# A hybrid decoder block: places for the last V chunks, and the order of the last job's branch sums

**Profile.** One profiled execution on the slowest core, in us unless ns is written; L12 is line 12 of the kernel. 1 busy time (PEld: TensorE's weight loads), 2 busy tenths in 40 slices (PEclk: granted clock), 3 DMA queues, 4 the chain that ended last, 5 costly groups with the idle time before them and its releaser, 6 DMA issues.

```text
span 1818.7 us, 38814 instructions; the slowest of 8 cores (1801.2 to 1818.7 us)
## 1 busy us (share of the span) xinstructions
PE 1678.2 (92%) x14192; PEld 741.9 (41%) x14192; DVE 529.8 (29%) x790; ACT 1397.7 (77%) x1681; POOL 403.0 (22%) x557
## 2 busy tenths in 40 slices
PE   3699999999999989999999999999999999999996
PEld 1344444443444334334333334344333344344435
DVE  2356766655000020223213223123124031222312
ACT  1456666544333699999999999999999999999990
POOL 2223332223443130012111112121002021122322
PEclk9899999999999899999999999999999999999998
DMA  9744656324664384476678575687437385777794
GB/s 199 204 142 146 168 151 162 102 83 82 119 116 95 100 178 123 116 146 119 162 176 141 138 159 123 162 166 145 120 91 148 107 165 155 143 158 133 161 193 89
DMA packets 264629, 253.89 MB, mean 140 GB/s; under 512 B 132896, under 2 KB 223136, under 8 KB 264320
## 3 DMA queue, kind: packets, MB, share of 16 engines
q0 software_dynamic: 138800, 94.14, 30.8%
q1 hardware_dynamic: 124928, 156.98, 30.0%
q10 hardware_dynamic: 720, 0.29, 0.1%
HBM read 241.13 MB, written 42.21 MB: 156 GB/s over the span
## 4 chain that ended last, share of the span: by engine, by line
PE 54%; ACT 27%; issue 12%; DMA 5%; DVE 1%; ACTq 0%; POOL 0%; POOLq 0%; DVEq 0%; SPq 0%
PE ps L83 23%; ACT b_LW L1422 18%; PE b_Z L1085 9%; PE b_Z L1159 6%; ACT b_LW L1415 6%; PE b_Z L1119 4%; PE b_Z L1179 3%; PE b_Z L1170 3%; DMA xs<-hT 3%; PE psr L83 1%; PE b_Z L1128 1%; PE b_Z L1090 1%; DMA b_V<-v_d 1%; DMA Wk<-w_in 1%; PE lg L339 1%
## 5 line engine op out<-in xcount | busy, mean ns | idle before, releaser
L1415 ACT ACTIVATE b_LW<-b_Z 128x1024 bf16<-128x1024 f32 (+1 forms) x592 | 542.0, 987 | 33.7 <-PE b_Z L1085 16.5
L1422 ACT ACTIVATE b_LW<-b_Z 128x1024 bf16<-128x1024 f32 (+1 forms) x592 | 522.0, 975 | 13.8 <-PE b_Z L1128 13.5
L1085 PE MATMUL b_Z<-b_QT,b_KT 64*128 64x256 bf16 (+1 forms) x4736 | 411.9, 270 | 66.3 <-ACT b_LW L1415 32.9
L1085 PEld LDWEIGHTS b_Z<-b_QT,b_KT 64*128 64x128 bf16 x4736 | 161.3, 94 | 352.2 <-issue 342.9
L1128 PE MATMUL b_Z<-b_LW,b_cb 128*128 128x512 bf16 (+1 forms) x1184 | 293.8, 371 | 0.0
L1345 DVE CAST b_CS<-b_Z 128x512 bf16<-128x512 f32 (+1 forms) x127 | 79.2, 624 | 448.3 <-PE b_Z L1119 448.3
L83 PE MATMUL ps<-xwo,wt 128*128 128x512 bf16 x896 | 197.9, 381 | 4.3 <-ACT fo L693 3.6
L1021 POOL TENSOR_TENSOR f_mg<-f_m 128x512 bf16<-128x512 f32 (+1 forms) x40 | 41.9, 1047 | 599.6 <-DVE f_m L1312 598.7
L1159 PE MATMUL b_Z<-b_LW,b_V 128*64 128x256 bf16 (+1 forms) x2368 | 162.3, 281 | 8.4 <-DMA b_V<-v_d 6.5
L1128 PEld LDWEIGHTS b_Z<-b_LW,b_cb 128*128 128x128 bf16 x1184 | 92.0, 98 | 126.7 <-issue 59.4
L1347 DVE TENSOR_TENSOR b_CS<-b_Z,b_base 128x512 bf16<-128x512 f32 x152 | 105.0, 691 | 126.5 <-PE b_Z L1119 126.5
(11 more groups left out here) (103 smaller groups left out, 1433.4 us busy)
## 6 DMA issues: line engine op xcount, KB each, us to landing
b_KT<-kt_d SPq DMA_DIRECT2D x138, 512.0 KB, 4.8
b_V<-v_d SPq DMA_DIRECT2D x69, 512.0 KB, 6.2
xs<-hT SPq DMA_DIRECT2D x15, 2048.0 KB, 12.0
f_wr<-w_br POOLq DMA_DIRECT2D x37, 256.0 KB, 7.6
v_d<-vo POOLq DMA_DIRECT2D x65, 128.0 KB, 2.9
kt_d<-kto POOLq DMA_DIRECT2D x64, 128.0 KB, 2.0
g_d<-fo POOLq DMA_DIRECT2D x64, 128.0 KB, 2.1
f_wr<-w_out POOLq DMA_DIRECT2D x32, 256.0 KB, 7.3
```

What stands on the lines that cost most here:

```text
L1085: ins = e.matmul(z[:, c0 + lo:c0 + 256], lhsT=KT[rh * 64:(rh + 1) * 64, sl, pp * 512 + j * 128:pp * 512 + (j + 1) * 128], rhs=QT[rh * 64:( ...
L1415: e.activation(out=cols(LW[:, s % RS, x * 1024:(x + 1) * 1024], 2, half), in_=cols(first_pass_bank(x), 2, half), func=AF.Softplus).then_in ...
L1422: e.activation(out=cols(LW[:, s % RS, x * 1024:(x + 1) * 1024], 2, half), in_=cols(second_pass_banks(s)[:, x * 1024:(x + 1) * 1024], 2, ha ...
```

**Timings so far.**

- median of three runs: 1820.72 us
- span of the profiled execution, slowest core: 1818.7 us
- spans of the 8 cores: 1801.2 to 1818.7 us
- PE busy: 1678.2 us (92%)
- ACT busy: 1397.7 us (77%)
- DVE busy: 529.8 us (29%)
- POOL busy: 403.0 us (22%)
- DMA moved: 253.89 MB, mean 140 GB/s

**Computes.**

```python
w = jnp.where(visible, jnp.exp(jax.nn.log_sigmoid(z) + later), 0.0)   # stick-breaking weights
oa = jnp.einsum('bhqk,bhkd->bhqd', w.astype(v.dtype), v, ...)          # the V products
...
branches = jnp.stack([oa * jax.nn.silu(za), ob * jax.nn.silu(zb)], axis=2)
y = jnp.einsum('blgc,gcd->blgd', branches, w_branch)
g = jax.nn.sigmoid(gates.reshape(b, lp, N_BRANCH, D_MODEL))
merged = jnp.sum(g * y, axis=2)
return x + jnp.einsum('bld,de->ble', merged, w_out)
```

**Change tried.** The last batch has 21 steps, so six V chunks. The first three keep their places in `V`; the other three go to two parts of `mg` and one of `brA`, which have no reader then. Their loads no longer wait for V products but for the last filler tile, and they share one semaphore. In the last job the four second-branch products of each of the first six `y` tiles are issued ahead of the wait for the first branch, and the first-branch products are added to them later.

```diff
+        def v_of(c):
+            i = c - batches[-1]["c0"] - NV
+            if i < 0:
+                return V[:, c % NV, :]
+            return mg[:, i * 2048:(i + 1) * 2048] if i < 2 else brA[:, 0, :]
...
             load_za(7)
-            for c in range(batches[-1]["c0"], batches[-1]["c1"]):
+            for c in range(batches[-1]["c0"], batches[-1]["c0"] + NV):
                 load_v(c)
+            e.wait_ge(ev_rdy, NIT)
+            for c in range(batches[-1]["c0"] + NV, batches[-1]["c1"]):
+                ch = chunks[c]
+                e.dma_start(out=v_of(c)[:, 0:ch["m"] * 512].rearrange("p (j c) -> p j c", c=512),
+                            in_=vsrc[:, ch["lo"]:ch["lo"] + ch["m"], :]).then_inc(ld_vl, 16)
...
-                if s == chunks[stp["chunk"]]["s0"]:
-                    e.wait_ge(ld_v[sl], 16 * (stp["chunk"] // NV + 1))
+                if s == chunks[c]["s0"]:
+                    if c < batches[-1]["c0"] + NV:
+                        e.wait_ge(ld_v[c % NV], 16 * (c // NV + 1))
+                    else:
+                        e.wait_ge(ld_vl, 16 * (batches[-1]["c1"] - batches[-1]["c0"] - NV))
...
             bank_of = [0, 1, 2, 3, 6, 7]
+            e.wait_ge(ev_rdy, NIT)
+            e.wait_ge(brb_rdy, jobs[-1]["tq"] + 1)
+            for k in range(6):
+                if k < NWR:
+                    e.wait_ge(ld_wr[(NTILE + k) % NWR], 16 * ((NTILE + k) // NWR + 1))
+                else:
+                    e.wait_ge(ld_wl, 16 * 11)
+                branch_sum(Z[:, bank_of[k] * 512:(bank_of[k] + 1) * 512], last_w(k), tiles[NTILE + k], 1, True)
             for k in range(16):
...
-                if k == 0:
-                    e.wait_ge(ev_rdy, NIT)
-                if k < NWR:
-                    e.wait_ge(ld_wr[(NTILE + k) % NWR], 16 * ((NTILE + k) // NWR + 1))
-                else:
-                    e.wait_ge(ld_wl, 16 * 11)
                 job_here(tl)
                 if k >= 6:
                     e.wait_ge(ev_rdy, NIT + k - 5)
                 if tl["kind"] == "y":
-                    branch_sum(bank, last_w(k), tl, 0, True)
-                    branch_sum(bank, last_w(k), tl, 1, False).then_inc(yo_rdy, 1)
+                    if k >= 6:
+                        branch_sum(bank, last_w(k), tl, 1, True)
+                    branch_sum(bank, last_w(k), tl, 0, False).then_inc(yo_rdy, 1)
```

More of the change, by code:

```diff
@@ L770, in phase_sb @@
         ld_wr = [T.sem("f_ld_wr%d" % i) for i in range(NWR)]
-        ld_wl = T.sem("f_ld_wl")
+        ld_wl, ld_vl = T.sem("f_ld_wl"), T.sem("b_ld_vl")
         ld_gg = [T.sem("f_ld_gg%d" % i) for i in range(2)]
@@ L1146, in values @@
                 bt = batches[stp["b"]]
-                sl, j = stp["chunk"] % NV, stp["j"]
+                c, j = stp["chunk"], stp["j"]
+                vt = v_of(c)
                 if stp["i"] == 0:
                     e.wait_ge(w_rdy, 2 * (bt["s0"] + bt["n"]))
-                if s == chunks[stp["chunk"]]["s0"]:
-                    e.wait_ge(ld_v[sl], 16 * (stp["chunk"] // NV + 1))
+                if s == chunks[c]["s0"]:
[3 more added lines that the diff above has]
+                        e.wait_ge(ld_vl, 16 * (batches[-1]["c1"] - batches[-1]["c0"] - NV))
                 lo = 128 if stp["half"] else 0
@@ L1158, in values @@
                         h = 2 * pp + rh
-                        ins = e.matmul(O[rh * 64:(rh + 1) * 64, c0 + lo:c0 + 256], lhsT=V[:, sl, j * 512 + h * 64:j * 512 + (h + 1) * 64],
+                        ins = e.matmul(O[rh * 64:(rh + 1) * 64, c0 + lo:c0 + 256], lhsT=vt[:, j * 512 + h * 64:j * 512 + (h + 1) * 64],
                                        rhs=LW[:, s % RS, w0 + lo:w0 + 256], start=(stp["i"] == 0 and pp % 2 == 0), stop=True,
```

**Estimate beforehand.** It took TensorE's work after the last batch's second pass to set the end on every core. Terms of -6.5 us (V wait), -0.7 us (moved products) and +0.4 us (clock) sum to -6.8 us: 1813.9 us, range 1809.5 to 1818.5.

**Effect.** The kernel needs nearly the same time, 0.45% less.

The changed kernel took 1815.66 us in the median of ten runs, the kernel before 1823.54 us beside it; the ratio is 0.9955, 95% interval 0.994 to 0.997. Two of the ten runs of each kernel were slow ones of over 1899 us; they stand in the medians, and the ratio leaves them out. Of 1823.54 us that is 8.2 us less (5.5 to 10.9). The profiled execution has a span of 1810.0 us on its slowest core, core 2; the eight cores took 1795.4 to 1810.0 us.

The account below looks back on a forecast made before the run.

Parts of the forecast that it names:

- The loads land in time: Last batch's V loads: all six issue near 1753 us and land before the first V products at 1776.8 us.
- The feared other side: Early V loads delay last weight and gate loads by more than 6.8 us: about 1827 us; chance of slower 0.04.
- The wait: Last V products: TensorE's standstill after 96 products for the fourth V chunk's load goes entirely, -6.5 us.
- The clock: V products: without the rest between them, some reduced clock (0.76 and 0.68) may reach further work, +0.4 us.
- The moved sums: Last job: 24 second-branch products fit TensorE's 3.1 us wait for VectorE; earlier start 0.4 us, cadence 0.3 us: -0.7 us.

**Why the prediction was right, and which steps of it failed.**

The main cause of the 8.2 us is the wait for the fourth chunk of V, with the lower clock that it left behind. With the new places alone, and the old order of the branch sums, the kernel took 0.9967 of the time (0.9949 to 0.9985), 6.0 us less; with the new order alone 0.9997 (0.9981 to 1.0013). In the traces the V products of the last batch fell from 17.00 to 9.78 us in the mean of eight cores: 4.86 us of standing still, 1.97 us in the 72 products behind it, 0.21 us in the 96 ahead, which started at the lower clock on three cores before and on two after, and 0.19 us because the products now overlap.

**The loads land in time: held.** The prediction let all six chunks go out near 1753 us and land well before use. In the profile after (core 2) they went out from 1754.0 to 1756.7 us, took 8.4 to 13.4 us, and the last was there 8.6 us before the first V product. The feared other side, early V loads that delay the last weights and gates, did not come: no wait of TensorE or VectorE for them stands in the trace of any core, and the gate loads landed in 5.2 us (median) where they took 7.4 us before.

**The wait was mis-sized.** The prediction took off 6.5 us, the row of the slowest core, and held the path to be alike on each core. On the eight cores of the trace before, the wait was 6.34, 6.50, 5.00, 2.78, 5.30, 5.24, 5.01 and 2.71 us, 4.86 us in the mean. Which core is the last changes from run to run, so the mean was the better number. The difference is mainly in the load itself: from the end of the first chunk's products to its landing, it took 6.39 and 6.09 us on the two cores with the shortest waits, and 8.29 to 10.03 us on the others. Why it differs between cores, no run shows.

**The clock had the wrong sign.** The prediction saw a granted clock of 0.76 and 0.68 in the V products and 1.00 behind, feared that without the rest between them some of the reduced clock would reach further work, and took back 0.4 us. But for the 72 products behind it, that rest was what lowered the clock. In slices of 2 us core 2 of the kernel before reads (start:end, length, busy us with counts of PE, PEld, DVE, ACT and POOL, granted clock, DMA share, GB/s):

```profile
1768.94:1770.94 2.00, 1.43 (x27) 1.16 (x22) 0.00 (x0) 0.00 (x0) 0.00 (x0) 1.00 1.09 260
1770.94:1772.94 2.00, 0.00 (x0) 0.00 (x0) 0.00 (x0) 0.00 (x0) 0.00 (x0) 0.96 1.00 358
1772.94:1774.94 2.00, 0.00 (x0) 0.00 (x0) 0.00 (x0) 0.00 (x0) 0.00 (x0) 0.50 0.86 314
1774.94:1776.94 2.00, 1.57 (x16) 1.55 (x18) 0.00 (x0) 0.00 (x0) 0.00 (x0) 0.50 0.22 85
1776.94:1778.94 2.00, 2.00 (x22) 1.93 (x20) 0.00 (x0) 0.00 (x0) 0.00 (x0) 0.50 0.00 0
1778.94:1780.94 2.00, 2.00 (x35) 1.97 (x32) 0.00 (x0) 0.00 (x0) 0.00 (x0) 0.83 0.00 0
```

On this core the clock goes from its higher level of 2.4 GHz (1.00) to 1.2 GHz (0.50) while TensorE stands still, stays there for the first products behind the wait, and comes back while they run. The mean of 0.68 on core 1 hides the same order: 0.50 up to 1794.0 us, 0.96 from there to 1796.4 us. On six of the eight cores the clock fell within the wait, 1.8 to 3.7 us ahead of the next product. On the two with the shortest waits it fell only behind it, as on core 3, where the products went on at 1784.34 us after a wait of 2.78 us:

```profile
1783.00:1784.00 1.00, 0.00 (x0) 0.00 (x0) 0.00 (x0) 0.00 (x0) 0.00 (x0) 1.00 0.86 331
1784.00:1785.00 1.00, 0.66 (x13) 0.69 (x15) 0.00 (x0) 0.00 (x0) 0.00 (x0) 1.00 0.30 114
1785.00:1786.00 1.00, 1.00 (x15) 1.00 (x12) 0.00 (x0) 0.00 (x0) 0.00 (x0) 0.55 0.04 14
```

With 22 useless products put into that wait, and all else as before, the same 72 products took 4.12 to 4.20 us on every core, instead of 5.65 to 6.57 us. So the clock gave 2.0 us in the mean of the eight cores (6.09 to 4.13 us) where the prediction took back 0.4 us. Not every wait lowers the clock: with those useless products, TensorE of core 2 still stood still for 3.35 us, and the 72 products behind took 4.12 us. The Trainium skill's page "TensorE: Matmul & The Clock Gate", section "HAM oscillation — how this bites in real kernels", describes matmuls that start slowly behind each wait for a DMA; the slices of core 2 above agree, with 16 products in 1.57 us behind the wait and 27 in 1.43 us ahead of it.

**The moved sums: the size held, part of their worth was missed.** The prediction gave the second-branch products, issued ahead of the wait for VectorE's product, 0.7 us: 0.4 us for the earlier start and 0.3 us for a step of 0.83 us from tile to tile instead of 0.87 us. VectorE's first multiply starts 1.02 us after its product with the gate instead of 1.46 us, two tiles take 1.66 us, and the stretch from the last V product to the closing run of 57 output products shrank from 12.15 us (seven of eight cores) to 11.28 us, by 0.87 us. What was missed is the clock again, both ways. With the places alone the clock fell in or just behind the 3.12 us wait for VectorE's product on six of eight cores, and this stretch took 13.44 us in the mean; with useless products in that wait it took 12.15 us on all. The moved sums fill the wait, 1.3 us in the mean beside their 0.87 us. Against that, TensorE has become the faster partner behind it and now waits four times, 0.41 to 0.71 us each, between single output products; on two of eight cores the closing run of 57 then took 7.88 and 8.07 us instead of 6.4 us, 0.3 us in the mean. With the moved sums alone that happened on all eight cores: the run grew from 6.51 to 8.05 us in the mean, more than the 1.07 us by which the stretch ahead of it shrank.

**Why the total came out close.** The wait was taken 1.6 us too large (6.5 against 4.9 us), and the clock 2.4 us too small (-2.0 us gained behind the wait against 0.4 us taken back). The rest nearly matches, so 6.8 us were forecast and about 8 us came. That the sum came so close is partly luck: two terms were wrong, in opposite directions.

What is open: on which cores a wait lowers the clock, as the 3.12 us wait did on one of eight before and on six with the places alone; and why the closing run is slow on two cores in the changed kernel and on eight with the moved sums alone. That the four short waits ahead of it are the reason is argued from their place in the traces; filling them was not tried.

**What to carry to other kernels.**

A wait of TensorE costs its length and can cost a stretch at the lower clock behind it (here 4.86 us and 2.0 us in the mean), so read the granted clock in slices across it, and price a wait that you remove with both. When one wait goes, look at the next one downstream: here the places alone brought 7.2 us in the V products of the traces and 6.1 us in the end, because a 3.1 us wait that had been harmless on seven of eight cores then cost 1.1 us more. Work moved into a wait can be worth more as filling than as work, and for a time that the slowest of eight cores sets, take a wait from all eight.

**What the runs showed that I had not expected.**

- In the traces the parts of the change do not add up: 6.1 us less for the places alone, 0.2 us more for the order alone, 8.0 us less together. The ratios, 0.9967, 0.9997 and 0.9955, point the same way, but their intervals are too wide to show it. Each part alone was followed by a lower clock further on, the places behind the wait for VectorE's product, the order in the closing run.
- The same 3.12 us wait was followed by slow products on one core of eight in the kernel before, on six with the places alone, and on six with the wait for V filled.
- With the V wait gone and the next one filled, all eight cores took 28.01 or 28.02 us from the first V product to the end of the closing run, where the kernel before spread from 34.28 to 38.20 us and the changed one from 27.04 to 28.74 us.
